# Reading the decode rows' retention states: queries kept still and states streamed through four column groups, in place of states kept still and queries streamed

## The chip, the cores and the metric

The kernel runs on one core of one Trainium2 chip. The metric is the time of one execution on the device in microseconds (us); lower is better. A core has a tensor engine (PE, with its weight loads shown apart as PEld), a vector engine (DVE), a scalar engine (ACT), a general engine (POOL), and a queue engine that issues most transfers (SP). Each engine runs its own instructions in order, and they meet at semaphores.

## The reference

One layer of a hybrid decoder is computed for 256 prompt tokens (one sequence) and 8 decode rows (eight sequences, one new token each): a retention branch and an RWKV branch side by side, merged by gates, then a mixture of 32 experts of which each token takes two. The change concerns the retention branch of the decode rows alone. With one new token the chunk has length one, and per head the reference does this:

```python
# per head h; q, k, v: (B=8 rows, 128), S: (8, 128, 128); gamma of the head
S_new = S * gamma + k[b, :, None] * v[b, None, :]     # new state of row b
o[b]  = q[b] @ S_new[b]                               # output of row b, 128 numbers
o     = head_norm(o) * ret_gn_w * silu(gate)          # mean and variance over the 128
```

(The reference adds the new token's own product apart from the old state's; both kernels read it out of the new state, which is the same sum.) All numbers are float32.

## The kernel before

The program has a mixer phase and an expert phase. The mixer phase first normalises and transposes the tokens (a prologue), then runs over eight blocks of 128 channels. Block i is one retention head and two RWKV heads. The work is a software pipeline: in pass i the "front" of block i (projections, retention, preparation of RWKV) runs beside the "back" of block i-1 (the RWKV recurrence), so there are nine passes: the first without a back, the last without a front. Each engine has its part of a pass in a function (`pe_pass`, `act_pass`, `dve_pass`, `sp_pass`, `state_pass` and `out_pass` of POOL), and its order there is written out by hand; engines wait for each other by named semaphores (`done(engine, name, i)` waits until the name has been raised i+1 times).

Tokens stand in columns: columns 0 to 255 are the prompt, 256 to 263 (TP to T) the eight decode rows. A projection (`project`) is a chain of 8 matmuls of 128x128 weights with 264 columns, written as two halves of 4; every float32 matmul of the source appears as two instructions in the trace. Two PSUM banks (`pj`) serve the projections in turn; the six others are `M[0]` to `M[5]`.

The end of the front in `pe_pass`, which the change touches, has this order. Scores times values give the prompt's retention output in `M[5]`, columns 0 to 255. `kv_mm`: four matmuls of two rows each give k times v of the eight decode rows, two rows to a bank. The first half of the gate projection U_GB runs while DVE forms the eight new states `snew` (128x128 each, in `room1`) from the old ones and those banks. PE then waits for `snew_ready` and reads the states (lines 860 to 862):

```python
for b in range(B):
    last = mm(pe, M[5][:, TP + b:TP + b + 1], snew[:, b, :], qr[:, TP + b:TP + b + 1], False, True, True)
last.then_inc(sem("o_mm"), 1)
```

Here the state is the stationary operand (128x128) and one column of the rotated query `qr` streams: eight matmuls. After them come a transpose of small RWKV rows (`sv`, line 864; ACT copies the result to `svt`, which SP later spreads by a scratch in DRAM), the second half of U_GB, a wait for `o_copy` (ACT copies `M[5]`, all 264 columns, to `os_`), and the product `omean_mm` that gives the mean for the head norm. DVE subtracts the mean (`oc`), closes the front, and pass i+1 begins on PE with the projection U_RK.

The rotation of queries and keys is `rotary` in `dve_pass` (line 1043): three products and a sum for 264 columns. For the keys one more small sum writes the eight decode columns to `krx`, a tile with 32 columns for each pair of rows, of which two are used and the rest are zero (POOL clears it once, line 1495); `krx` is transposed for `kv_mm`.

After the mixer phase a barrier and the expert phase follow: routing, then for each of eight groups of four experts products with weights that SP streams from DRAM into a ring of 19 pieces of 1 MB. Ten pieces are requested at the end of the last front (`early_pieces`, line 1381); the others start after the barrier.

Of the kernel before, what the change touches and what calls it, by code (L numbers as in the profile page):

```python
# [64 lines left out]
def constants():  # L65
# [54 lines left out]
    out["pair"] = pair  # L120
    return {k: np.ascontiguousarray(v.astype(np.float32)) for k, v in out.items()}
# [106 lines left out]
def mixer_phase(nc, a, o, k, w_in, alloc, sem, psum, cst, keep, pieces, early):  # L228
    with ExitStack() as ctx:
# [54 lines left out]
        pair = front_buf("pair", [P, 2])  # L284

# [27 lines left out]
        with nc.Block() as block:  # L313
# [38 lines left out]
            def _(act):  # L352
# [17 lines left out]
                for n, t in (("rope", rope[:]), ("retcol", retcol[:]), ("mk", mk[:]), ("mlo", mlo[:]),  # L370
                             ("scanm", scanm[:]), ("pair", pair[:])):
                    act.dma_start(t, k[n]).then_inc(sem("const_in"), 16)
# [15 lines left out]
                act.wait_ge(sem("const_in"), 16 * 13)  # L388
# [81 lines left out]
        rkk, bonus = front_tok("rkk"), front_tok("bonus")  # L470
        qr, kr, vr = front_tok("qr"), front_tok("kr"), front_tok("vr")
        ta, tb = front_tok("ta"), front_tok("tb")
        krx, vrx = front_buf("krx", [P, B // 2, 32]), front_buf("vrx", [P, B // 2, 32])
        sg, thg = tok("sg"), kks
# [115 lines left out]
        def project(pe, i, use, half):  # L590

            n = slot_of[use]
            if half == 0:
                bank_free(pe, i, use)
                last_pass(pe, f"w_in{n}", 16 * i)
            width = TX if use in (U_RK, U_R, U_RV) else T
            for kk_ in range(half * KT // 2, (half + 1) * KT // 2):
                last = mm(pe, pj[use % 2][:, 0:width], wslot[n][:, kk_, :], xt[:, kk_, 0:width], kk_ == 0, kk_ == KT - 1)
            if half:
                last.then_inc(sem("projected"), 1)  # L600
# [3 lines left out]
        def pe_pass(pe, i, n, wst):  # L604
# [240 lines left out]
            if front:  # L845
                done(pe, "sc_ready", i)
                done(pe, "kvt_copy", i)
                mm(pe, M[5][:, 0:TP], kvt[:, 2, :], sc[:, 0:TP], True, False, True)
                mm(pe, M[5][:, P:TP], kvt[:, 3, :], sc[:, TP:TP + P], False, True, True)
                done(pe, "vd_ready", i)  # L850
                mm(pe, M[4][:, 0:P], kvt[:, 0, :], vd[:, 0, :], True, False)
                mm(pe, M[4][:, 0:P], kvt[:, 1, :], vd[:, 1, :], False, True).then_inc(sem("stp_mm"), 1)
                done(pe, "vdiag_ready", i)
                for j in range(PAIRS):
                    two = slice(j * 32, j * 32 + 2)
                    last = mm(pe, M[j][:, 0:2 * P], ks8[two, 0, :], vdiag[two].rearrange("r b d -> r (b d)"), True, True)
                last.then_inc(sem("kv_mm"), 1)
                project(pe, i, U_GB, 0)
                done(pe, "snew_ready", i)
                for b in range(B):  # L860
                    last = mm(pe, M[5][:, TP + b:TP + b + 1], snew[:, b, :], qr[:, TP + b:TP + b + 1], False, True, True)
                last.then_inc(sem("o_mm"), 1)
                done(pe, "sv_ready", i)
                nc.tensor.transpose(M[1][:, 0:P], sv[:].rearrange("p m b -> p (m b)"), ident[:]).then_inc(sem("svt_mm"), 1)
                project(pe, i, U_GB, 1)
                done(pe, "o_copy", i)
                mm(pe, M[0][:, 0:T], mean128[:], os_[:], True, True).then_inc(sem("omean_mm"), 1)
# [3 lines left out]
        def act_pass(act, i, n):  # L871
# [102 lines left out]
            if front:  # L974
# [3 lines left out]
                done(act, "o_mm", i)  # L978
# [22 lines left out]
        def dve_pass(dve, i, n):  # L1001
# [41 lines left out]
            def rotary(nm, use, tabs, dst):  # L1043
# [7 lines left out]
                if nm == "k":  # L1051
                    V.tensor_tensor(krx[:, :, 0:2], by_pairs(ta), by_pairs(tb), add)
# [431 lines left out]
        with nc.Block() as block:  # L1484
# [9 lines left out]
            def _(pool):  # L1494
                nc.gpsimd.memset(krx[:], 0.0)
                nc.gpsimd.memset(sv[:], 0.0)
                nc.gpsimd.memset(vrx[:], 0.0)
                for n in ("w", "a", "gb"):
# [547 lines left out]
```

## Time and profile before

| | |
|---|---|
| time, median of 3 runs | 800.2 us (799.64 to 800.35) |
| the profiled execution: its time | 797.4 us |
| the profiled execution: its span, first to last instruction | 795.8 us |
| PE busy | 716.7 us (90% of the span) |
| PE weight loads busy | 513.5 us (65%) |
| DVE busy | 386.8 us (49%) |
| ACT busy | 180.9 us (23%) |
| POOL busy | 104.8 us (13%) |
| mean granted clock of PE | 0.972 of full speed |
| moved by DMA | 177.70 MB, 223 GB/s over the span |

The profile is one execution. Busy time of PE is modelled: matmuls are pipelined, and a recorded duration (say 0.39 us) reaches over the next ones, so the spacing of starts tells what one costs. A line of the timeline merges neighbours of one kind: start, length of the whole group, engine, source line, output and inputs, the tile that the array is used as (128*32 is 128 rows by 32 columns), the streamed operand's shape, the count, and in brackets the idle time before it with what ended it. Products made by the helper `mm` all have its line, L310. The tile `room` is `snew` (it lies in `room1`), `ks` is `ks8`, `ys` is `os_`, which shares its memory, and `xn` and `x` lend room to parts of the recurrence.

### The profile page before, as it was taken

The numbers are of one execution on the slowest core, as the hardware profiler recorded it, in microseconds if no ns is written. First come the engines' busy times: TensorE is split into PE (matmuls) and PEld (weight loads), VectorE is DVE, ScalarE is ACT, GpSimd is POOL, SyncE is SP. The second block draws the span as 40 slices with busy tenths as digits, with TensorE's granted clock in tenths as the row PEclk, the third lists the DMA queues.
The fourth block names the chain that finished last, engine by engine and source line by source line (L and its number), as shares of the span: only waits on it lengthen the run. The fifth ranks groups of instructions, "written<-read, shape, count | busy, mean of one in ns | idle before, by whom it ended". The sixth has DMA issues, their size and how long they took to land. (4 is left out here: it accounts for less than half of the span.)

```text
span 795.8 us, 18057 instructions
## 1 busy us (share of the span) xinstructions
PE 716.7 (90%) x7167; PEld 513.5 (65%) x7167; DVE 386.8 (49%) x984; ACT 180.9 (23%) x443; POOL 104.8 (13%) x111
## 2 busy tenths in 40 slices
PE   2789999999999999999999998995799998696884
PEld 1467877878878778778778776555665644453431
DVE  3124465576575585585675665653413233122224
ACT  3131331332322423413313312022010010000003
POOL 0010041041041041131320411410000000000000
PEclk9989999999999999999999999998899999989988
DMA  9943753844834835635547437934679999999992
GB/s 251 261 108 102 194 127 106 208 115 126 196 92 134 192 86 162 156 105 152 141 106 186 133 112 244 413 97 190 286 310 419 418 418 418 420 418 420 419 400 94
DMA packets 113226, 177.70 MB, mean 223 GB/s; under 512 B 8057, under 2 KB 93395, under 8 KB 100380
## 3 DMA queue, kind: packets, MB, share of 16 engines
q1 hardware_dynamic: 108220, 166.50, 62.6%
q0 software_dynamic: 2944, 9.18, 4.1%
q10 hardware_dynamic: 2016, 1.38, 0.7%
q8 instruction: 33, 0.54, 0.3%
q14 instruction: 13, 0.11, 0.0%
HBM read 168.67 MB, written 8.36 MB: 222 GB/s over the span
## 5 line engine op out<-in xcount | busy, mean ns | idle before, releaser
L310 PE MATMUL banks<-xt,wall 128*128 128x264 f32 (+1 forms) x1024 | 256.8, 398 | 7.2 <-PEq L144 6.5
L310 PEld LDWEIGHTS banks<-xt,wall 128*128 128x128 f32 x1024 | 189.4, 191 | 49.1 <-issue 9.3
L1754 PE MATMUL banks<-ring,xg 128*32 128x256 f32 x1024 | 66.6, 406 | 20.1 <-DMA ring<-in_expert_w_gate_dram 18.2
L1754 PEld LDWEIGHTS banks<-ring,xg 128*32 128x32 f32 x1024 | 38.5, 117 | 49.4 <-issue 34.0
L1726 PE MATMUL banks<-G,xn 128*128 128x128 f32 x384 | 45.8, 280 | 0.0
L1726 PEld LDWEIGHTS banks<-G,xn 128*128 128x128 f32 x384 | 44.4, 195 | 0.1
L1790 PE MATMUL banks<-ysb,SW 128*128 128x512 f32 (+1 forms) x84 | 39.9, 610 | 0.0
L310 PE MATMUL banks<-wall,merged 128*128 128x512 f32 (+1 forms) x128 | 34.6, 495 | 2.3 <-issue 1.8
L1777 PE MATMUL banks<-ring,hT 128*32 128x512 f32 x256 | 29.3, 595 | 6.2 <-ACT hT L1851 6.2
L1971 DVE TENSOR_TENSOR x<-x,banks 128x512 f32<-128x512 f32 (+1 forms) x42 | 28.7, 684 | 9.4 <-PE banks L1790 9.4
L310 PE MATMUL banks<-xt,wlast 128*128 128x264 f32 x128 | 31.9, 393 | 0.0
L1964 DVE COPY xg<-banks 128x512 f32<-128x512 f32 x8 | 5.5, 691 | 46.7 <-PE banks L1726 46.7
L1308 POOL TENSOR_TENSOR prod<-st,vbc 128x512 f32<-128x512 f32 x8 | 10.1, 1267 | 136.3 <-DMA vbc<-scr_rows 136.3
L1986 DVE SCALAR_TENSOR_TENSOR th<-th,banks 128x256 f32<-128x256 f32 x8 | 3.4, 422 | 50.8 <-ACT th L1845 50.8
L1790 PEld LDWEIGHTS banks<-ysb,SW 128*128 128x128 f32 (+1 forms) x84 | 10.3, 154 | 26.0 <-DVE x L1971 19.8
L310 PEld LDWEIGHTS banks<-xt,wlast 128*128 128x128 f32 x128 | 23.3, 192 | 5.8 <-issue 2.7
L883 ACT ACTIVATE mshift<-banks,pt 128x272 f32<-128x272 f32 x24 | 11.7, 489 | 54.2 <-PE banks L310 54.2
L310 PEld LDWEIGHTS banks<-wall,merged 128*128 128x128 f32 (+1 forms) x128 | 12.9, 139 | 15.3 <-issue 12.6
L1777 PEld LDWEIGHTS banks<-ring,hT 128*32 128x32 f32 x256 | 7.8, 109 | 21.8 <-issue 17.3
L1214 DVE SCALAR_TENSOR_TENSOR room<-room,dcol,banks 128x256 f32<-128x256 f32 x32 | 13.2, 476 | 16.5 <-PE banks L310 16.5
L442 PE MATMUL banks<-c_ident,x_tok 128*128 128x128 f32 x16 | 5.5, 446 | 14.6 <-DVE xs_tok L409 14.6
L2003 DVE COPY ysb<-banks 128x512 f32<-128x512 f32 x8 | 5.5, 692 | 23.7 <-PE banks L1777 23.7
(388 smaller groups left out, 1158.8 us busy)
## 6 DMA issues: line engine op xcount, KB each, us to landing
wall<-in_w_in_dram SPq DMA_DIRECT2D x64, 512.0 KB, 4.2
ring<-in_expert_w_gate_dram SPq DMA_DIRECT2D x32, 1024.0 KB, 25.3
ring<-in_expert_w_up_dram SPq DMA_DIRECT2D x32, 1024.0 KB, 26.2
ring<-in_expert_w_down_dram SPq DMA_DIRECT2D x28, 1024.0 KB, 26.5
vbc<-scr_rows SPq DMA_DIRECT2D x16, 640.0 KB, 7.6
wlast<-in_w_in_dram SPq DMA_DIRECT2D x8, 512.0 KB, 4.1
room<-in_state_ret_dram SPq DMA_DIRECT2D x8, 512.0 KB, 5.2
out_ret_s_dram<-room POOLq DMA_DIRECT2D x8, 512.0 KB, 4.0
```

Source lines behind the costliest of these rows:

```text
L310: return nc.tensor.matmul(out, lhsT, rhs, start=start, stop=stop, skip_group_check=loose)
L442: nc.tensor.transpose(psum[kk][:, t * P:(t + 1) * P], sb["x_tok"][:, t, kk * P:(kk + 1) * P], ident[:])
L883: A.activation(mshift[m][:, 1:TX + 1], pj[use % 2][:, 0:TX], ACT.Copy, scale=pt[:, PX["mu_" + nm]:PX["mu_" + nm] + 1]).then_inc(sem(f"mu_{ ...
L1214: last = V.scalar_tensor_tensor(out=snew[:, bs, :], in0=sin_[:, bs, :], scalar=dcol[:, 2:3], in1=M[j][:, 0:2 * P].rearrange("p (b v) -> p ...
L1308: then(G.tensor_tensor(prod[:], st[:], key(3), mult))
L1726: last = mm(XG[kk // 4][:, (kk % 4) * P:(kk % 4 + 1) * P], xn[:, tt, kk * P:(kk + 1) * P], G[q % 2][:, tt].rearrange("p e s -> p (e s)"), ...
L1754: last = mm((GB, UB)[m][quad(i), 0:DE], xg[q % 2][:, kk, quad(i)], place(stage * QE + i)[:, kk * DE:(kk + 1) * DE], start=(kk == 0), stop= ...
L1777: last = mm(YB[hf][quad(i), :], hT[:, f, quad(i)], place(stage * QE + i)[:, at:at + 512], start=(f == 0), stop=(f == DE // P - 1))
L1790: mm(SB[hf][rows(tt), :], SW[q % 2][:, cols(tt)], ysb[:, hf * 512:(hf + 1) * 512], start=True, stop=True).then_inc(sem("scat_mm"), 1)
L1964: V.tensor_copy(xg[q % 2][:, 4:8, :], XG[1][:].rearrange("p (k s) -> p k s", k=4)).then_inc(sem("xg_copy"), 1)
L1971: V.tensor_tensor(x[rows(tt), tt, hc], x[rows(tt), tt, hc], SB[hf][rows(tt), :], add).then_inc(sem("scat_add"), 1)
L2003: V.tensor_copy(ysb[:, 512:1024], YB[1][:, :]).then_inc(sem("y_copy1"), 1)
```

## The change

The eight matmuls with the states stationary go. In their place, each of four matmuls keeps two rows' queries stationary: a tile `qrx` of 32 columns for a pair (two used, the rest zero, 128x32) against which both states of the pair stream, 256 columns. The four outputs lie in the four 32-partition groups of one bank (`M[2]`), so each matmul uses another group of 32 array columns. Row b's output is then in partition 32*(b//2)+b%2, in the half b%2 of the columns (the other half is the query against the wrong state and is not used). ACT copies the bank (128x256) to `sc`, whose former content has been used by then. Two matmuls with a constant selector `osel` (128x8 for each half) turn the rows back to columns and put them in `M[5]`, columns 256 to 263: stationary 128x128 of `sc`, 8 columns streamed. To cover the copy, the second half of U_GB is cut in two quarters, one before the selector products and one behind them.

Beside that: DVE writes `qrx` by one more small sum in the query's `rotary`; POOL clears `qrx` once, before the first pass; ACT's queue loads `osel` (8 KB) in the prologue, as a seventh constant there; `o_mm` and `o_copy` are raised twice a pass; `bonus` takes over the memory of `rkk`, which makes room.

```diff
+    osel = np.zeros((P, 2, B))
+    for b in range(B):
+        osel[b // 2 * 32 + b % 2, b % 2, b] = 1
+    out["osel"] = osel
...
+        osel = front_buf("osel", [P, 2, B])
...
-                             ("scanm", scanm[:]), ("pair", pair[:])):
+                             ("scanm", scanm[:]), ("pair", pair[:]), ("osel", osel[:])):
                     act.dma_start(t, k[n]).then_inc(sem("const_in"), 16)
...
-                act.wait_ge(sem("const_in"), 16 * 13)
+                act.wait_ge(sem("const_in"), 16 * 14)
...
-        rkk, bonus = front_tok("rkk"), front_tok("bonus")
+        rkk = bonus = front_tok("rkk")
...
+        qrx = front_buf("qrx", [P, B // 2, 32])
...
-        def project(pe, i, use, half):
+        def project(pe, i, use, half, quarter=None):
...
-            for kk_ in range(half * KT // 2, (half + 1) * KT // 2):
+            steps = range(half * KT // 2, (half + 1) * KT // 2)
+            if quarter is not None:
+                steps = steps[quarter * KT // 4:(quarter + 1) * KT // 4]
+            for kk_ in steps:
                 last = mm(pe, pj[use % 2][:, 0:width], wslot[n][:, kk_, :], xt[:, kk_, 0:width], kk_ == 0, kk_ == KT - 1)
-            if half:
+            if half and quarter != 0:
                 last.then_inc(sem("projected"), 1)
...
                 project(pe, i, U_GB, 0)
                 done(pe, "snew_ready", i)
-                for b in range(B):
-                    last = mm(pe, M[5][:, TP + b:TP + b + 1], snew[:, b, :], qr[:, TP + b:TP + b + 1], False, True, True)
+                for j in range(PAIRS):
+                    last = mm(pe, M[2][j * 32:(j + 1) * 32, 0:2 * P], qrx[:, j, :], snew[:, 2 * j:2 * j + 2, :].rearrange("p b v -> p (b v)"), True, True)
                 last.then_inc(sem("o_mm"), 1)
                 done(pe, "sv_ready", i)
                 nc.tensor.transpose(M[1][:, 0:P], sv[:].rearrange("p m b -> p (m b)"), ident[:]).then_inc(sem("svt_mm"), 1)
-                project(pe, i, U_GB, 1)
-                done(pe, "o_copy", i)
+                project(pe, i, U_GB, 1, 0)
+                pe.wait_ge(sem("o_copy"), i * 2 + 1)
+                for b in range(2):
+                    last = mm(pe, M[5][:, TP:T], sc[:, b * P:(b + 1) * P], osel[:, b, :], False, b == 1, True)
+                last.then_inc(sem("o_mm"), 1)
+                project(pe, i, U_GB, 1, 1)
+                pe.wait_ge(sem("o_copy"), i * 2 + 2)
                 mm(pe, M[0][:, 0:T], mean128[:], os_[:], True, True).then_inc(sem("omean_mm"), 1)
...
-                done(act, "o_mm", i)
+                act.wait_ge(sem("o_mm"), i * 2 + 1)
+                A.copy(sc[:, 0:2 * P], M[2][:, 0:2 * P]).then_inc(sem("o_copy"), 1)
+                act.wait_ge(sem("o_mm"), i * 2 + 2)
                 A.copy(os_[:], M[5][:, 0:T]).then_inc(sem("o_copy"), 1)
...
-                if nm == "k":
-                    V.tensor_tensor(krx[:, :, 0:2], by_pairs(ta), by_pairs(tb), add)
+                V.tensor_tensor({"q": qrx, "k": krx}[nm][:, :, 0:2], by_pairs(ta), by_pairs(tb), add)
...
+                nc.gpsimd.memset(qrx[:], 0.0)
```

## Rows read from the trace of the kernel before

**Rows 1.** The page: busy time, share of the span, instructions of each engine.
```profile
PE 716.7 (90%) x7167; PEld 513.5 (65%) x7167; DVE 386.8 (49%) x984; ACT 180.9 (23%) x443; POOL 104.8 (13%) x111
```

**Rows 2.** Busy time in one pass: PE, PEld, DVE, ACT, POOL, clock, DMA share, GB/s.
```profile
254.80:311.40 56.60, 56.60 (x626) 44.65 (x626) 36.48 (x96) 16.89 (x43) 12.55 (x12) 1.00 0.55 139
```

**Rows 3.** The chain that ended last: start us, length us, what.
```profile
546.67 3.65 PE banks L1689 x16
...
641.51 25.28 DMA ring<-in_expert_w_gate_dram
```

**Rows 4.** Timeline of PE, end of pass 3, and the next pass's transpose.
```profile
250.44 0.71 PE L310 MATMUL banks<-vdiag,ks 2*128 2x256 f32 x8
...
251.09 2.05 PE L310 MATMUL banks<-xt,wlast 128*128 128x264 f32 x8
...
252.75 0.39 PE L310 MATMUL banks<-xt,wlast 128*128 128x264 f32 x1
...
253.02 1.95 PE L310 MATMUL banks<-qr,room 128*128 128x1 f32 x16
...
254.82 0.31 PE L864 MATMUL banks<-c_ident,sv 128*128 128x128 f32 x1
...
254.97 1.95 PE L310 MATMUL banks<-xt,wlast 128*128 128x264 f32 x8
...
256.75 0.61 PE L310 MATMUL banks<-ys,c_mean 128*128 128x264 f32 x2
...
311.43 0.31 PE L864 MATMUL banks<-c_ident,sv 128*128 128x128 f32 x1
```

**Rows 5.** Timeline of ACT and DVE in the same stretch.
```profile
247.93 0.38 ACT L963 COPY ks<-banks 128x256 f32<-128x256 f32 x1
...
251.30 1.66 DVE L1214 SCALAR_TENSOR_TENSOR room<-room,dcol,banks 128x256 f32<-128x256 f32 x4 [2.08 <-PE banks L310]
...
253.24 0.17 DVE L1221 COPY sv<-ba 128x8 f32<-128x8 f32 x1
...
255.00 0.38 ACT L979 COPY ys<-banks 128x264 f32<-128x264 f32 x1 [4.11 <-PE banks L310]
```

**Rows 6.** Timeline in short windows: column groups in the experts and in the output projection.
```profile
576.96 0.42 PE L1754 MATMUL banks<-ring,xg 128*32 128x256 f32 x4 [0.93 <-DVE xg L1964]
...
577.17 0.64 PE L1754 MATMUL banks<-ring,xg 128*32 128x256 f32 x8
...
531.04 0.40 PE L310 MATMUL banks<-wall,merged 128*8 128x256 f32 x4
...
531.36 0.19 PEld L310 LDWEIGHTS banks<-wall,merged 128*128 128x128 f32 x1 [0.43 <-issue]
```

**Rows 7.** Timeline of pass 3 around the rotations: DVE and PE.
```profile
228.46 0.69 DVE L1137 COPY xn<-banks 128x512 f32<-128x512 f32 x1
...
230.30 1.09 PE L310 MATMUL banks<-xn,a2i 64*64 64x128 f32 x16
...
231.76 0.17 DVE L1052 TENSOR_TENSOR krx<-ta,tb 128x8 f32<-128x8 f32 x1
231.85 0.43 DVE L1053 TENSOR_TENSOR kr<-ta,tb 128x264 f32<-128x264 f32 x1
```

**Rows 8.** Timeline: ACT in the prologue, POOL's clearing, and the start of pass 0.
```profile
15.52 0.39 ACT L377 COPY xt<-banks 128x272 f32<-128x272 f32 x1 [0.87 <-PE banks L443]
...
41.49 0.20 POOL L1497 MEMSET vrx<- 128x128 f32 x1
...
46.83 0.19 PEld L310 LDWEIGHTS banks<-lwa,wst_w 128*128 128x128 f32 x1
```

**Rows 9.** Timeline of the last front: ACT, SP and POOL.
```profile
481.70 0.26 ACT L982 COPY svt<-banks 40x128 f32<-40x128 f32 x1
...
486.51 1.76 SPq L187 DMA_DIRECT2D ring<-in_expert_w_gate_dram  x4
...
499.49 1.27 POOL L1311 TENSOR_TENSOR st<-st,vbc 128x512 f32<-128x512 f32 x1 [5.76 <-DVE sa L1027]
```

## Prediction

> **What bounds the kernel now.** First the page's busy times: PE has 90% of the span, no other engine over half of it [rows 1]. A share says little over two phases, so next the busy times by stretch. Through a pass PE is busy for all of the 56.60 us, at the full granted clock (1.00, so 2.4 GHz), with 0.55 of the DMA engines in use and 36.5 us of DVE [rows 2]; the seven passes with a front and a back have such a row each, and this is one. So the mixer phase is bound by PE's instruction stream, and what leaves that stream leaves the time unless a wait takes its place. Then the chain that ended last: after the barrier PE starts at 546.67 us, and from 641.51 us on it waits for expert weights [rows 3]. That stream of weights is a bound of its own, but it is started from the mixer's end (ten pieces at the last front's close, the others behind the barrier), so an earlier mixer moves it whole.
>
> Then the timeline of the place itself [rows 4, 5]. The last instruction of the first half of U_GB starts at 252.75, and the next could follow 0.222 later (8 in 1.78 from 254.97 to 256.75). DVE ends the new states at 251.30+1.66 = 252.96 and PE's first state product starts at 253.02, so the wait for `snew_ready` costs PE only some 0.05. The 16 state instructions hold it until 254.82: 1.80 us, or 0.1125 for an instruction that streams one column. It is not the streaming but the 128-column weight load that is paid. From 252.75 to the mean product at 256.75 are 4.00 us, eight times in the run (from one pass's transpose of `sv` to the next, 254.82 to 311.43, are 56.61).
>
> **The change part by part.**
>
> *The state products in column groups.* Four matmuls are eight instructions, 128x32 stationary, 256 columns. The experts run this form: four start together at 576.96 and the next four at 577.17, so a round of four costs 0.21 [rows 6]. The decode rows' output projection also issues its four groups in the order of the new code: its last round starts at 531.04 and the following full-array load at 531.36, so the last round and the way back to the full array cost 0.32 to 0.33 [rows 6]. Two rounds: 0.21+0.33 = 0.54. The nearest other row is `kv_mm`, eight instructions of 256 columns in four row groups, 250.44 to 251.09 = 0.65 [rows 4]; the column form is nearer, so I take 0.54, and keep 0.43 (two rounds, free exit) and 0.65 as ends. On the way in the array also changes form; with the same 0.33 after 252.75 the first one starts at 253.08 instead of 253.02 (between 0.27, the wait for DVE alone, and 0.33; I take 0.33).
>
> *The transpose of `sv`.* It now comes 1.2 us sooner. Its wait is for DVE's six small copies, the last ending at 253.24+0.17 = 253.41 [rows 5]; PE is there at 253.08+0.54 = 253.62. So it doesn't wait, with 0.15 to spare, and costs its 0.15 as before (254.82 to 254.97).
>
> *U_GB in quarters.* The same eight instructions, 0.89 and 0.89.
>
> *The selector products.* Four instructions, 128x128 stationary and 8 columns: the old state products but for 7 columns, so 4 x 0.1125 = 0.45. The dearer end is the transpose's 0.15 each, 0.60.
>
> *Sum of a pass*: 0.33+0.54+0.15+0.89+0.45+0.89 = 3.25 against 4.00, a saving of 0.75 us, provided that no wait opens.
>
> *The two waits for ACT.* In the new order (first state product at 253.08) the second round starts at 253.29 and a record of it lasts 0.40 [rows 6], to 253.69. ACT begins 0.03 after its releaser (the state products end at 254.97, the copy starts at 255.00), copies 128x256 in 0.38 (the copy of `ks`), and PE hears of a semaphore 0.06 after (252.96 to 253.02) [rows 4, 5]: 254.17. PE arrives at 253.62+0.15+0.89 = 254.66, so 0.49 of cover by the transpose and the first quarter. Without that cover the whole round trip of some 0.5 us a pass would stand open. The second wait: the selectors start at 254.66, the last at 255.00 and ends near 255.26; copy 255.29 to 255.67, heard at 255.73; PE needs it at 255.11+0.89 = 256.00, so 0.27 of cover by the second quarter. Behind either wait on PE stand only the selectors, the second quarter and the mean product, and behind ACT's two waits its copies to `os_` and `svt` and the tanh of U_GB, which needs the projection's end anyway. ACT had been idle 4.11 us before its copy [rows 5].
>
> *`svt` on the last front.* ACT's copy to `svt` now follows the later copy to `os_`: it ends 0.07 before the mean product where it ended 1.2 before. In passes with a successor SP issues the spreading only behind other loads. On the last front it issues it at once, and POOL's step there, 1.15 later against PE, has 5.76 us of idle time before its next one waits for DVE [rows 9]. The early expert pieces, at 486.51, wait for the front's close on DVE, which follows the mean product. No cost.
>
> *DVE's `qrx`.* The twin for keys pushes its successor from 231.76 to 231.85, so 0.09 a pass [rows 7]. What follows on DVE ends in the copy at 228.46+0.69 = 229.15, and PE asks for it at 230.30: 1.1 us of cover. Without cover it would cost 8 x 0.09 = 0.7. SP reloads the query weights 0.09 later, a pass ahead of their use.
>
> *Prologue.* ACT's queue issues one more load (0.4 to 0.5 us), before a copy that had waited 0.87 for PE; POOL clears one more tile (at most 0.20) before it lets ACT and DVE begin, and PE needs what ACT stages only at 46.83 [rows 8]. Zero. That `bonus` lies over `rkk` adds no wait: DVE writes both in its own order, the second behind the product that reads the first.
>
> All eight fronts have this block, the first included, and each saves 0.75: **6.0 us**. Own time of the profiled execution: 797.4 (span 795.8 and 1.6 around it) becomes 791.4. The median of the runs is 800.2, 2.8 above that execution; I apply the same difference: 794.2. Ends: without any cost of changing the array's form and with 0.43 for the selectors a pass takes 0.27+0.43+0.15+1.78+0.43 = 3.06, saving 0.94, in all 7.5 (792.7). With 0.65, 0.60 and 0.1 of late `os_` copy it takes 3.61, saving 0.39, in all 3.1 (797.1).
>
> **A rule that speaks against it.** In these rows column groups with all 128 rows in use run side by side: four instructions start together at 576.96 and the next four only 0.21 later [rows 6]. The Trainium skill ("TensorE: Matmul & The Clock Gate", Part 3, "The mechanism") says that a weight load overlaps with matmuls in flight only when its row group differs. Column groups of full height share all row groups, so by that rule they would take turns. The rows of this case disagree.
>
> **The rivals.**
>
> *The groups take turns (slower).* If eight instructions with two different stationaries run one after the other, they cost 8 x 0.21 + 0.12 = 1.80 in place of 0.54: +1.26, so a pass loses 0.51 and the run 4.1, to 804.3. It decides as soon as the block takes over 1.29. That is the rule above in this kernel's numbers. Against it: the same form twice in this trace, one with only 8 columns stationary. For it: there the streams are weights landed by DMA or fixed, here tiles of `room1` just written by DVE. 7%.
>
> *The round trip is not covered.* If the selectors wait for ACT, by a later start or a slower copy than 0.38, what is left of the saving shrinks; with 0.4 a pass gone (a copy 0.9 late) it is 2.8 in all: 797.4. For it: the cover of the second wait is 0.27, on estimates of record ends. Against: ACT is idle before both. 12%.
>
> *The saving is given back.* If the expert weights, which end the run, came no sooner, the time would stay at 800.2. Against it: the pieces are requested from the front's close and the barrier, not from a clock. 7%.
>
> **How the numbers follow.** Forecast 72%, uncovered round trip 12%, given back 7%, in turns 7%; the remaining 2% for a saving beyond 7.5 us. Faster by over 0.2% (1.6 us, about what a measurement of this kernel can tell from no change) are the first, the second and the last, less a little: 0.85; same 0.08; slower 0.07. The forecast's own range is 792.7 to 797.1; the range reaches to the uncovered case and takes the scatter of the runs (0.4 us) on both sides: 792.3 to 797.8.
>
> **What would show it.** Right: the spacing of the `sv` transposes falls from 56.61 to 55.86; from the last instruction of U_GB's first half to the transpose 0.87 instead of 2.07; four selector instructions some 0.11 apart; no idle time of PE before the selectors or the mean product, released by ACT; the chain behind the barrier unchanged, 6 us sooner. Wrong: state products 0.21 apart one by one; PE idle before L310 on ACT; the barrier's start sooner than 546.67 by less than the passes saved.

## The result and the profile after

The changed kernel takes **792.1 us** (median of six runs, 789.79 to 792.42) against 798.9 us for the kernel before in the runs beside it (796.08 to 800.35): ratio 0.9915, 95% interval 0.9893 to 0.9937, so 6.8 us less. The forecast was 794.2, from 800.2. The time lies 0.2 us below the low end of the range. Of the 2.1 us between forecast and result, 1.3 are the level of the kernel before (800.2 became 798.9), and 0.8 are saving that the sum did not have. The interval of the saving is 5.0 to 8.5 us, so the times alone don't show that it is more than the 6.0 of the sum; the stages below have to.

The busy time of the page, then one pass from transpose to transpose (the columns are those of [rows 2]), then the chain:

```profile
PE 715.1 (90%) x7135; PEld 507.4 (64%) x7135; DVE 387.8 (49%) x992; ACT 183.8 (23%) x451; POOL 105.6 (13%) x112
```
```profile
252.87:308.76 55.89, 55.89 (x625) 43.49 (x621) 36.61 (x98) 17.26 (x44) 12.62 (x13) 1.00 0.55 142
```
```profile
540.56 3.64 PE banks L1705 x16
...
636.37 25.11 DMA ring<-in_expert_w_gate_dram
```

PE has 32 instructions fewer than in [rows 1], four a pass (16 state products became 8 and 4). It is still busy for the whole of a pass, at the same clock of 1.00, and the pass is 0.72 us shorter than in [rows 2]. The chain behind the barrier starts 6.11 us sooner than in [rows 3]; PE's first wait for expert weights comes 5.14 sooner.

The end of pass 3 on PE, and the next pass's transpose (start, length, engine, line, operation, output<-input, stationary, stream, count, and in brackets idle time ahead and what ended it):

```profile
250.33 2.05 PE L315 MATMUL banks<-xt,wlast 128*128 128x264 f32 x8
...
252.30 0.64 PE L315 MATMUL banks<-room,qrx 128*32 128x256 f32 x8
252.87 0.33 PE L873 MATMUL banks<-c_ident,sv 128*128 128x128 f32 x1
253.04 1.06 PE L315 MATMUL banks<-xt,wlast 128*128 128x264 f32 x4
253.93 0.51 PE L315 MATMUL banks<-osel,sc 128*128 128x8 f32 x4
254.29 1.14 PE L315 MATMUL banks<-xt,wlast 128*128 128x264 f32 x4
255.27 0.61 PE L315 MATMUL banks<-ys,c_mean 128*128 128x264 f32 x2
...
308.76 0.33 PE L873 MATMUL banks<-c_ident,sv 128*128 128x128 f32 x1
```

and ACT's two copies in it:

```profile
253.01 0.37 ACT L993 COPY sc<-banks 128x256 f32<-128x256 f32 x1 [2.88 <-PE banks L315]
...
254.47 0.38 ACT L995 COPY ys<-banks 128x264 f32<-128x264 f32 x1 [1.09 <-PE banks L315]
```

These are the lines that answer to [rows 4, 5]. The last instruction of U_GB's first half starts at 250.33+2.05-0.39 = 251.99 (0.39 is the length of one such record, [rows 4]). Read from start to start:

| part | predicted us | measured us |
|---|---|---|
| entry into the state products | 0.33 | 0.31 |
| two rounds of state products | 0.54 | 0.57 |
| transpose of `sv` | 0.15 | 0.17 |
| first quarter of U_GB | 0.89 | 0.89 |
| four selector instructions | 0.45 | 0.36 |
| second quarter of U_GB | 0.89 | 0.98 |
| sum (4.00 before) | 3.25 | 3.28 |

No line of PE in the block has a bracket: PE waits nowhere in it. The first copy ends at 253.38; heard 0.06 later, that is 0.49 ahead of the selectors, as predicted. The second ends at 254.85, 0.36 ahead of the mean product on the same reckoning (predicted 0.27).

A stage table of the two profiled executions, each stage cut at the start of an instruction of PE:

| stage | before us | after us | difference |
|---|---|---|---|
| to the first product of pass 0 | 41.25 | 42.03 | +0.78 |
| from there to the transpose of pass 0 | 44.15 | 43.41 | -0.74 |
| seven spacings of the transposes | 395.85 | 390.98 | -4.87 |
| last transpose to the barrier's product | 65.42 | 64.14 | -1.28 |
| barrier to the first wait for expert weights | 94.84 | 95.81 | +0.97 |
| from there to the end | 154.29 | 154.43 | +0.14 |
| span | 795.8 | 790.8 | -5.0 |

The first and the fifth line wander from execution to execution of one kernel: in three profiled executions of the kernel after the first is 42.03, 42.89 and 40.99 and the fifth 95.81, 95.09 and 95.81; in two of the kernel before 41.25 and 41.70, 94.84 and 95.81. The middle three lines are the change: -6.89. Two of them were forecast. The fourth was not: the block behind the last transpose is 2.40 us in place of 1.93, so this stage should have become 0.47 longer, and it became 1.28 shorter. It comes again: in three profiled executions with the products of before it is 65.42, 65.19 and 65.19, in three of the kernel after 64.14, 64.30 and 64.02. There are 1.75 us to be explained (1.6 by the means of three), and the experiment with fewer products and the four behind it, which move the program, are about them.

### The profile page after: what moved, and what is told of

The parts are those of the page before. It is cut to its first block and busy times, and to the rows that moved or that the text cites. A ratio compares the mean times of both kernels' runs of the same rounds, so it can differ in the third digit from the quotient of the medians.

```text
span 790.8 us, 18035 instructions
## 1 busy us (share of the span) xinstructions
PE 715.1 (90%) x7135; PEld 507.4 (64%) x7135; DVE 387.8 (49%) x992; ACT 183.8 (23%) x451; POOL 105.6 (13%) x112
## 5 line engine op out<-in xcount | busy, mean ns | idle before, releaser
L315 PE MATMUL banks<-xt,wlast 128*128 128x264 f32 x128 | 33.9, 398 | 0.0
```

Source lines behind the costliest of these rows:

```text
L315: return nc.tensor.matmul(out, lhsT, rhs, start=start, stop=stop, skip_group_check=loose)
```

## The experiments

**The kernel before and the kernel after once more.** Unedited, the first to see what can be told, the others to time the change on other chips.

> The kernel before against itself. It tells what a comparison on one chip makes of no change, and its trace gives a second execution of before. Theory: ratio 1.000 within 0.3%; passes 56.61 apart as in the first trace to 0.02; where the two executions differ by over 0.3 us it is in the prologue's products with wlora, in the first pass or behind the barrier, at another granted clock. Rival (executions differ within the passes): the spacing of the transposes of sv changes.

Measured: 798.29 us against 797.37, ratio 1.0009 (0.9989 to 1.0029). A difference of 0.2% is what can just be told. The transposes are 56.61 apart in this execution too.

> The changed kernel once more, beside fresh runs of the kernel before on the same chip. Theory (the gain is PE's own instruction stream, 0.72 us a pass as its first trace shows, and the absolute time of either kernel wanders by some 2 us with TensorE's granted clock in the prologue and behind the barrier): ratio near 0.9928, that is 5.8 us less, whatever the two absolute times are; transposes of sv 55.89 apart. Rival (the change gains more than its block shows, some 6.8 us as the first comparison had it, by a part outside the block): ratio 0.991 or lower and a difference in the trace outside the eight blocks that comes again.

Measured: 791.50 against 798.84, ratio 0.9915 (0.9888 to 0.9942).

> The changed kernel a third time, on the chip of this call, for the comparison with the one-selector version and with before against itself. Theory: 5.8 us less than before (ratio near 0.9928); its trace differs from its first two only in the prologue, the first pass and behind the barrier.

Measured: 791.38 against 797.37, ratio 0.9913 (0.9887 to 0.9939). The gain holds in three comparisons; the kernel before had medians of 797.4 to 798.9 in all of them, and the 800.2 on which the forecast stood was not met again. Both expectations had 5.8 us, a ratio of 0.9928; what came lies nearer to the rival's 0.991, though 0.9928 is inside both intervals, and the stage behind the last transpose, outside the eight blocks, is the difference that came again.

**The side parts alone.** The kernel before with `qrx`, the selector's load, its extra clearing and the shared tile, but the old state products:

```diff
+        qrx = front_buf("qrx", [P, B // 2, 32])
...
-                if nm == "k":
-                    V.tensor_tensor(krx[:, :, 0:2], by_pairs(ta), by_pairs(tb), add)
+                V.tensor_tensor({"q": qrx, "k": krx}[nm][:, :, 0:2], by_pairs(ta), by_pairs(tb), add)
```

> The kernel before with only the side parts of the change: the small sum for the padded queries, POOL's clearing, the load of the selector, bonus lying over rkk. The state products, the copies and the order of U_GB stay as before, so the padded queries and the selector are not read. Theory: all of it is covered, 0.0 us, at most 0.3. Rival one (the side parts cost): 8 x 0.09 = 0.7 us for the sum, or some 0.9 us in the prologue, later than before. Rival two (the side parts gain, and so explain a difference beyond 5.8): 1 us less.

Measured: 798.37 against 798.84, ratio 1.0005 (0.9984 to 1.0025), with the transposes 56.60 apart as before. The zeros of the sum (prologue, DVE's extra product, shared tile) stand.

**The groups made to take turns.** All four products in one column group, so that nothing can run side by side:

```diff
-                    last = mm(pe, M[2][j * 32:(j + 1) * 32, 0:2 * P], qrx[:, j, :], snew[:, 2 * j:2 * j + 2, :].rearrange("p b v -> p (b v)"), True, True)
+                    last = mm(pe, M[2 + j // 2][0:32, j % 2 * 2 * P:(j % 2 + 1) * 2 * P], qrx[:, j, :], snew[:, 2 * j:2 * j + 2, :].rearrange("p b v -> p (b v)"), True, True)
```

> The changed kernel with all four state products in the same group of 32 columns (the outputs side by side in two banks), so that nothing can run side by side. What ACT copies then lacks three of the four pairs, and the decode rows' retention output is wrong for it; the count, the sizes and the order of the instructions are the same. Theory: eight instructions take turns, 8 x 0.21 + 0.12 = 1.80 in place of 0.57, so 1.23 more a pass, 9.8 in all: some 4 us slower than before. Rival (it is not the column groups but the small stationary that gains): as fast as the changed kernel.

```profile
253.80 1.92 PE L315 MATMUL banks<-room,qrx 128*32 128x256 f32 x8
255.65 0.33 PE L873 MATMUL banks<-c_ident,sv 128*128 128x128 f32 x1
```

Measured: from the first product to the transpose 1.85 us instead of 0.57, so 1.28 a pass where the rival had 1.26. The time is 801.39 against 797.37, ratio 1.0039 (1.0020 to 1.0058): slower than the kernel before by 3.1 by the ratio, 4.0 by the medians. This is what the kernel would have been if the groups took turns. In the kernel after they don't: eight instructions in 0.57. (The four outputs lie in one group of partitions here, so three of the four pairs never reach what ACT copies.)

**One cover taken away at a time.** First the selectors directly behind the transpose, then both quarters ahead of the selectors:

```diff
-                project(pe, i, U_GB, 1, 0)
                 pe.wait_ge(sem("o_copy"), i * 2 + 1)
...
-                project(pe, i, U_GB, 1, 1)
+                project(pe, i, U_GB, 1)
```

> The changed kernel with the selector products right behind the transpose of sv, and the second half of U_GB whole behind them, so the first wait for ACT has no cover but the transpose. Theory: the round trip stands open. First state product at 0, transpose at 0.57, PE free at 0.74; ACT's copy ends at 1.08 and PE hears at 1.14, so PE idles 0.4 a pass, 3.2 us in all, and the gain against before shrinks to about 2.6 us. Rival (the quarter covers nothing that matters, PE would have gone on anyway): no difference to the changed kernel.

```profile
254.01 0.33 PE L873 MATMUL banks<-c_ident,sv 128*128 128x128 f32 x1
...
254.57 0.61 PE L315 MATMUL banks<-osel,sc 128*128 128x8 f32 x4 [0.23 <-ACT sc L992]
```

Measured: 795.39, ratio 0.9956 (0.9938 to 0.9974), a gain of 3.5; passes of 56.38, which is 0.49 over the kernel after. PE stands still for ACT's copy (the selectors start 0.56 after the transpose, which itself costs 0.17), and the four selectors take 0.46.

```diff
-                project(pe, i, U_GB, 1, 0)
+                project(pe, i, U_GB, 1)
                 pe.wait_ge(sem("o_copy"), i * 2 + 1)
...
-                project(pe, i, U_GB, 1, 1)
                 pe.wait_ge(sem("o_copy"), i * 2 + 2)
```

> The changed kernel with the second half of U_GB whole before the selector products, and the mean product right behind them, so the second wait for ACT has no cover. Theory: in the changed kernel's trace ACT ends the copy to os_ 0.56 behind the end of the selectors on PE and PE hears 0.06 later, so PE idles some 0.6 a pass, 4.9 us in all, and the gain against before shrinks to about 1 us. Rival (covered elsewhere): no difference to the changed kernel.

```profile
256.72 0.51 PE L315 MATMUL banks<-osel,sc 128*128 128x8 f32 x4
...
257.70 0.71 PE L315 MATMUL banks<-ys,c_mean 128*128 128x264 f32 x2 [0.47 <-ACT ys L994]
```

Measured: 797.23, ratio 0.9983 (0.9963 to 1.0002), a gain of 1.4 or none; passes of 56.61, as before the change. One open round trip of ACT (here 0.98 from the first selector to the mean product) takes back all that a pass saves. So this half of the split alone is worth the 0.72 us that the whole change saves in a pass.

**Fewer products still.** Each state streams its own 128 columns into a stationary of 8, two accumulating in a group; the copy halves and one selector is enough:

```diff
-                for j in range(PAIRS):
-                    last = mm(pe, M[2][j * 32:(j + 1) * 32, 0:2 * P], qrx[:, j, :], snew[:, 2 * j:2 * j + 2, :].rearrange("p b v -> p (b v)"), True, True)
+                for b in range(2):
+                    for j in range(PAIRS):
+                        last = mm(pe, M[2][j * 32:j * 32 + 8, 0:P], qrx[:, j, b, :], snew[:, 2 * j + b, :], b == 0, b == 1, True)
...
-                for b in range(2):
-                    last = mm(pe, M[5][:, TP:T], sc[:, b * P:(b + 1) * P], osel[:, b, :], False, b == 1, True)
+                last = mm(pe, M[5][:, TP:T], sc[:, 0:P], osel[:], False, True, True)
```

> A version meant to beat both: each state streams alone (128 columns, 16 instructions) against eight columns of which only its own row's is used, the two rows of a pair accumulate in one column group, so that the other half is never made; ACT copies 128x128 instead of 128x256 and one selector product does instead of two. Theory: the products stay at four rounds of 0.107, 0.43 and 0.12 for the way back, the selectors lose two of four instructions, 0.36 to 0.18: 0.18 less a pass, 1.4 us less than the changed kernel, 7.2 less than before. Rival (16 instructions are bound by their issue or their loads and not by streaming): the products take 0.2 us longer, and the version is as fast as the changed kernel.

```profile
250.09 0.62 PE L315 MATMUL banks<-room,qrx 128*8 128x128 f32 x16
250.65 0.33 PE L874 MATMUL banks<-c_ident,sv 128*128 128x128 f32 x1
250.81 1.06 PE L315 MATMUL banks<-xt,wlast 128*128 128x264 f32 x4
251.71 0.28 PE L315 MATMUL banks<-osel,sc 128*128 128x8 f32 x2
```

Measured: passes of 55.64, 0.25 below the kernel after (expected 0.18): sixteen instructions of half the columns take 0.56, and the selectors 0.13 in place of 0.36. But the time is 793.76, ratio 0.9946 (0.9926 to 0.9967), 2.4 us *over* the kernel after beside it (791.38). The loss is not in the passes that the edit shortens. It is in the stage behind the last transpose, 68.57 us in place of 64.14. That is the same stage, with the other sign, that was unexplained in the kernel after.

**Where that stage stands still.** PE's timeline of the last, back-only pass in the kernel before, the kernel after and the one with one selector. Each has a stretch of idle time that no wait of the kernel ends ("issue"). (Another, of 0.57, stands where this pass begins, at 484.36 before and 479.99 after; it is the same in every execution and plays no part.)

```profile
493.05 0.46 PE L310 MATMUL banks<-a,xn 64*64 64x64 f32 x16
493.33 0.41 PE L310 MATMUL banks<-xn 64*64 64x64 f32 x16
493.68 0.70 PE L310 MATMUL banks<-wall,merged 128*128 128x512 f32 x1
496.18 1.12 PE L310 MATMUL banks<-wall,merged 128*128 128x512 f32 x2 [1.80 <-issue]
```
```profile
489.31 1.98 PE L315 MATMUL banks<-wall,merged 128*128 128x512 f32 x4
491.22 0.44 PE L315 MATMUL banks<-xn 64*64 64x64 f32 x7
492.14 0.45 PE L315 MATMUL banks<-xn 64*64 64x64 f32 x9 [0.48 <-issue]
```
```profile
485.55 0.39 PE L315 MATMUL banks<-xn 64*64 64x64 f32 x10
488.77 0.35 PE L315 MATMUL banks<-xn 64*64 64x64 f32 x6 [2.83 <-issue]
489.05 3.62 PE L315 MATMUL banks<-wall,merged 128*128 128x512 f32 x4
```

The pause is 1.80 us in the kernel before, 0.48 after, 2.83 with one selector, and it lies at different products: in the kernel after ten matmuls later in the program than in the kernel before (three of `merged`, seven of the next group), with one selector seven earlier (six and one). In the window that ends 2 to 3 us ahead of the resumption, the DMA engines carry one packet of the queue for instructions. In the kernel before it is in 493 to 494:

```profile
q8 instruction: 1, 0.02, 6.4%
```

(packets, MB, share of the engines' time). The page of the kernel after counts 33 such packets with 0.54 MB, so 16.4 KB each. By narrower windows the packet starts at 493.64 in the kernel before (PE resumes at 496.18), at 489.72 after (492.14) and at 486.25 with one selector (488.77): 2.54, 2.42 and 2.52 us from packet to resumption, at a time when the expert pieces fill the DMA engines ([rows 9]: requested from 486.51 on). It is the first packet of that queue in a long time: between 193 and 489 the kernel after has none. Passes 2 to 7 are turns of one loop in PE's program, and the last pass stands behind it.

Theory: PE has run out of its program and waits for the next piece of it, at a place that is fixed in the code. In the built program a matmul with its weight load is two words of 64 bytes, a product four, and a packet of 16.4 KB is 256 words. The block stands three times in the code ahead of the last pass (twice written out, once in the loop). The change takes two products out of each and adds two words for its wait: 3 x 2 x 4 - 2 = 22 words fewer, so the place falls 22 words later, which is ten matmuls and two more words. The kernel with one selector has 3 x 4 + 2 = 14 words more than the kernel before: seven matmuls earlier. Both are the shifts that the timelines show. The Trainium skill ("Runtime: NRT & Kernel Launch", "Instruction fetch mechanics") says that an engine's program is streamed in blocks of 16 KiB, 256 instructions, by a DMA queue of the sequencer's own, and that crossing a boundary is mostly hidden. The packets agree with the size; in this stage the crossing is not hidden. (For most packets it is: of some 33 in an execution at most two have such a pause of over 0.2 us behind them.)

The rival: the pause belongs to the last pass's own waits and data, and its length to chance or to the wider products. To tell them apart the place is moved with nothing else changed: words that only pass, at the head of PE's program in the prologue. As pieces are 256 words, n words more at the head bring the place n words sooner among the products, or, which is the same, make the next such place fall 256-n words later: 234 words are 22 later.

**The kernel before, moved by 234 words.**

```diff
             def _(pe):
+                for _ in range(388):
+                    pe.wait_ge(sem("prow_zero"), 1)
                 pe.wait_ge(sem("ident_in"), 16)
...
                     last.then_inc(sem("lora_mm"), 1)
+                for _ in range(80):
+                    pe.wait_ge(sem("prow_zero"), 1)
```

(two waits make one word; the built programs of this run and of the last two are one word longer than meant).

> The kernel before with 234 words that only pass (waits on a semaphore that is long set) at the head of TensorE's program and behind its first products in the prologue; nothing else is changed. Theory (TensorE waits in the last pass for the next stretch of its own program, at a fixed place of the code; the change moved that place): the place then falls 22 words later among the last pass's products, where it lies in the kernel after. The pause of 1.8 us at 496.2 shrinks to some 0.5 us and moves there, the eight passes keep 56.6 us each, and the kernel is 1.3 us faster than before (797.5 against 798.8). Rival (the pause belongs to the waits or the data of the last pass): it stays 1.6 to 1.8 us at the product of the merged columns, and the time is that of the kernel before, or longer by what the added words cost.

```profile
500.97 0.44 PE L310 MATMUL banks<-xn 64*64 64x64 f32 x7
501.67 0.50 PE L310 MATMUL banks<-xn 64*64 64x64 f32 x9 [0.26 <-issue]
```

Measured: the pause has moved to the very product where the kernel after has it, behind seven of the sixteen, and is 0.26 instead of 1.80. The passes keep 56.61, and the stage behind the last transpose is 63.58 instead of 65.42: 1.84 gone, with no product of it changed. The time did not fall, it is 802.35 against 798.43 (ratio 1.0049, 1.0029 to 1.0069), because the words were mis-priced:

```profile
22.31 0.66 PE L444 MATMUL banks<-c_ident,x_tok 128*128 128x128 f32 x2 [22.31 <-issue]
```

The first transpose of the prologue starts at 22.31 where it was at 14.61, and pass 0 at 47.02 instead of 41.25. 5.77 lost there less 1.84 won are 3.9, which is the measured difference of the medians (the two profiled executions differ by 2.7, as their other stages wander). (With 160, 194 and 196 words at the head it starts at 18.65, 22.31 and 22.53: 0.11 us a word.) So the verdict of this run is in its stages, not in its time.

**The kernel after, moved by 36 words.** To where the kernel with one selector has the place:

```diff
+                for _ in range(72):
+                    pe.wait_ge(sem("prow_zero"), 1)
                 pe.wait_ge(sem("ident_in"), 16)
```

> The kernel after with 36 such words at the head of TensorE's program. Theory: the place moves 36 words ahead, to where the kernel with one selector has it; the pause grows from 0.5 to some 2.8 us, and the kernel is 2.3 us slower than the kernel after, 4.5 us faster than before instead of 6.8; the passes keep 55.9 us. Rival (the long pause of the kernel with one selector is due to its wider products or its copies): the pause stays near 0.5 us and the time at the kernel after's.

```profile
487.92 0.39 PE L315 MATMUL banks<-xn 64*64 64x64 f32 x10
491.14 0.48 PE L315 MATMUL banks<-xn 64*64 64x64 f32 x6 [2.83 <-issue]
491.55 3.78 PE L315 MATMUL banks<-wall,merged 128*128 128x512 f32 x4
```

Measured: the pause stands behind ten of the sixteen and is 2.83 us, as with one selector. The prologue is untouched here (pass 0 starts at 41.01), so the time can be read too: 794.61 against 798.43, ratio 0.9938 (0.9913 to 0.9963), a gain of 4.9 by the ratio and 3.8 by the medians, where 4.5 was expected and the kernel after has 6.8. The two intervals overlap, so it is the stage that decides. The twelve runs lie in two groups, eight from 794.53 to 795.43 and four from 789.48 to 793.63; only one, of the first group, was profiled, so the long pause may not cost every run the same. In the profiled execution the stage is longer by more than the pause, 70.14 against 64.14. What follows the pause shows why. The same 4.16 us behind it, in this kernel and in the kernel after (the last three columns are clock, DMA share and GB/s):

```profile
491.14:495.30 4.16, 4.16 (x12) 1.50 (x12) 0.00 (x0) 1.66 (x2) 0.00 (x0) 0.50 0.99 412
```
```profile
492.14:496.30 4.16, 4.16 (x65) 2.64 (x64) 3.28 (x5) 1.13 (x3) 2.41 (x3) 1.00 1.02 423
```

The granted clock is 0.50 (1.2 GHz) after PE had stood still for 2.83 us, and 1.00 after 0.48. The four of `merged` take 3.78 instead of the 1.98 that the kernel after shows for such a group (the counts don't compare: other products stand in the two stretches). With the 2.35 of longer pause and a second pause of 0.73 later in the pass, some 2.9 of the 6.0 are left, by subtraction, for the clock. It stays at 0.50 for 6.8 us here (490.20 to 497.03), and for half of that in the run with one selector (488.98 to 492.39), whose pause was the same 2.83 and whose stage is 1.6 shorter.

**One selector, moved by 200 words**, 160 ahead of the first wait and 40 behind the prologue's products:

```diff
+                for _ in range(320):
+                    pe.wait_ge(sem("prow_zero"), 1)
                 pe.wait_ge(sem("ident_in"), 16)
...
+                for _ in range(80):
+                    pe.wait_ge(sem("prow_zero"), 1)
```

> The kernel with one selector and 200 such words. Theory: the place falls 56 words later than in that kernel, some 42 words later than in the kernel before, and the fetch has landed by the time it is reached; the pause of 2.8 us goes to under 0.5, the last pass from 68.6 to some 64 us, the passes keep 55.65, and the time is some 4 us below that kernel's, 2 us below the kernel after's: 789 to 790. Rival: the last pass keeps its 68.6 us, and the time stays at 793 to 794.

```profile
489.08 0.68 PE L315 MATMUL banks<-xn 64*64 64x64 f32 x16
489.71 0.69 PE L315 MATMUL banks<-osq,c_mean 128*128 128x264 f32 x2
490.24 0.59 PE L315 MATMUL banks<-ysq,c_mean 128*128 128x256 f32 x2
```

Measured: no pause, the sixteen in one piece. The stage is 63.39 instead of 68.57, the passes keep 55.65, and the time is **788.75 us** against 798.43, ratio 0.9885 (0.9851 to 0.9919): 9.7 us below the kernel before and 2 to 3 below the kernel after, though pass 0 starts 1.5 later than in the kernel with one selector. This is the fastest version of the study.

**The kernel after, moved by 236 words**, which puts the place where the last run has it.

```diff
+                for _ in range(392):
+                    pe.wait_ge(sem("prow_zero"), 1)
                 pe.wait_ge(sem("ident_in"), 16)
...
+                for _ in range(80):
+                    pe.wait_ge(sem("prow_zero"), 1)
```

> The kernel after with 236 such words. Theory: the place falls 20 words later than in the kernel after, the pause of 0.3 to 0.5 us goes to nothing, and the kernel is 0.3 to 0.5 us faster than the kernel after, within what can be told of it. Rival: the pause stays.

```profile
496.27 0.60 PE L315 MATMUL banks<-osq,c_mean 128*128 128x264 f32 x2 [0.44 <-issue]
```

Measured: 796.08 against 798.43, ratio 0.9975 (0.9953 to 0.9998). The pause moved, as it should, behind the sixteen to the mean product, but it did not go: 0.44. Pass 0 starts at 46.99, 4.96 later than in the kernel after, which is the whole of the loss. That the pause stays, at the place where the last run had none, was not expected. The packet starts at 493.68, which is 13.3 us after the last transpose, and in the last run at 487.32, 12.8 after it. The place says where PE waits; how long hangs on when the packet comes as well.

The traces say by how much. In all thirteen profiled executions with such a pause PE resumes 2.4 to 2.6 us after the packet's start; in the run with one selector and 200 words it passes the place 2.39 after it, just as the piece has come, and so doesn't wait. The second pause of 0.73 (and one of 0.46 with one selector, one of 0.39 with the side parts alone) also ends 2.4 to 2.6 behind the start of a packet. So the length is no chance: it is what is left of some 2.5 us when PE gets to the place. Counted in the built programs, PE stops at word 3549 or 3550 in the kernel before, the kernel after, the one with one selector and the one moved by 36, and at word 3805 or 3806, 256 further, in the two moved by 234 and 236. What starts the packet was not tried. Nor was it tried whether the full DMA engines matter: two more packets come in the kernel after at 497.37 and 507.37, in stretches as full, and PE stops behind neither.

## Why the prediction was right, and where it was wrong

**The bound** was right: PE's instruction stream sets the passes, and 0.72 off the stream is 0.72 off the pass. **The block** was right by its terms: 3.28 for 3.25. The largest miss is the selectors, 0.36 for 0.45. That price came from the old state products, at 0.1125 an instruction, and it held: in the trace three of the four spacings are 0.11, and only the first is 0.03. The quarter behind them takes 0.98 for 0.89, so that the two together miss nothing (1.34 both ways). The price of the column groups, from the experts and the output projection [rows 6], held to 0.03, and so did the entry. Eight passes of 0.72 are 5.8 where the sum said 6.0; in the stage table it is 0.74 + 4.87 = 5.6, one of the seven spacings having lost only 0.53 (56.62 became 56.09; of the two other executions of the kernel after one has the 56.09 and one has 55.89).

**The waits** were right: both round trips lie under cover, with 0.49 and 0.36 to spare, and the two runs that took a cover away show what it is worth, 0.49 and 0.72 a pass. **The costs put at nothing** are nothing (ratio 1.0005 for the side parts alone).

**The rivals.** That the groups take turns was given 804.3: the kernel made to do so costs 1.28 a pass against the 1.26 worked out, and would have lost. The Trainium skill's rule on weight loads ("TensorE: Matmul & The Clock Gate", Part 3, "The mechanism") was read in the forecast as if groups of full height had to take turns; eight instructions take 0.57 in four groups and 1.85 in one, so that reading fails. The rule itself does not hold here either: the loads all use the same rows, and all eight are done 0.16 after the first begins, while the first product, of 0.40, still runs:

```profile
252.30 0.16 PEld L315 LDWEIGHTS banks<-room,qrx 128*32 128x32 f32 x8 [0.34 <-DVE room L1229]
```

In the kernel that takes turns the second load, too, starts 0.03 after the first product. What differs there is that the products don't run side by side. That the round trip is uncovered and that the saving is given back are both out: PE has no idle time in the block, and the barrier's product moved by 6.11.

**What was wrong** are two steps, and both are about what lies outside the block.

The first is the step from the saving of eight blocks to the saving of the run: "an earlier mixer moves it whole". It took everything behind the last block as rigid. The stage behind the last transpose held a pause of PE of 1.80 us that no group of rows shows, since only the block, the chain and the costliest lines were read there. The change shortened PE's program by 22 words ahead of it, and the pause came to lie ten matmuls later and fell to 0.48. That is 1.3 of the 1.75 us that the stage gained beyond the sum. Moving the place alone, with the kernel otherwise that of before, takes 1.84 from the stage; moving it the other way in the kernel after makes the stage 6.0 longer in the profiled execution, and the run 1.9 slower by the ratios (2.5 to 3.2 by the medians). The remaining 0.4 lies behind the pause, spread over the rest of the pass, and was not settled; the kernel before moved by 234 words has 0.3 of that kind. The forecast's "ends" allowed nothing for such a thing in either direction; by these runs it is worth -1.8 (the place moved alone) to +2.9 us (one selector: 68.57 for 65.42, of which 0.24 are its longer block).

The second is the level: "I apply the same difference", 2.8 us between the profiled execution and the median, and 0.4 for the scatter of the runs. That 0.4 was the spread of three runs. Twenty-nine runs of the kernel before on one chip spread from 795.45 to 802.40, and its medians in four comparisons are 797.4 to 798.9. The profiled execution at 797.4 was nearer to them than the 800.2. A forecast of the saving alone (6.0) on the profiled execution would have been 791.4, within a microsecond of the result, though partly by luck: its level is 1.5 low and its saving 0.8 short, and the two offset.

## What to carry to other kernels

A product of one column cost 0.11 us an instruction here, and so did one of eight columns: not the columns streamed are paid for, and the load of the 128-column stationary is the likely price, though no run took it apart. Turned round, so that the state streams and the small operand stands in column groups, sixteen instructions become eight in 0.57 us, provided that the way back through another engine has work over it: here a quarter of a projection on either side, worth 0.49 and 0.72 us a pass where the change saves 0.72. And a program that is some words shorter or longer moves every later place where the engine must fetch its code, and the first such place behind a loop was worth up to 2.8 us here: before a small saving is believed or given up, look for idle time that no wait ends, and when a forecast crosses such a place, give it a term of its own with both signs.

## What the hardware showed that was not expected

At the first place behind the loop where PE needs a new piece of its program, it waits until some 2.4 to 2.6 us after the piece's packet of 16.4 KB starts: 1.80, 1.63 and 1.36 us in three profiled executions with the products of before, 0.48, 0.53 and 0.26 in three of the kernel after, 2.83 with the place 14 words ahead, and with it 42 words behind nothing in one run and 0.44 in another. The DMA engines are full then (share about 1.0); whether that matters was not tried.

After the two pauses of 2.83 the granted clock fell to 0.50, for 6.8 us in one and 3.4 in the other, and four matmuls of 512 columns took 3.78 and 3.62 us in place of 1.98; after the pauses of 1.80 and 0.48 it stayed at 1.00. Beside the kernels with the short pause or none the stage is 6.0 and 5.2 longer, so a pause of this length cost about twice itself.

Words that only pass a wait long satisfied are not free: 0.11 us each at the head of PE's program (the first transpose starts at 18.65 with 160 of them, at 22.31 with 194).
